# Rotary exchange of halves on the DMA engines, in a fused decoder layer on eight cores

### Which function is being tuned?

```python
def rope(t, positions):
    half = HEAD_DIM // 2                       # 32
    ang = positions.astype(jnp.float32)[..., None] * inv_freq
    cos = jnp.cos(ang)[:, :, None, :]
    sin = jnp.sin(ang)[:, :, None, :]
    t1, t2 = tf[..., :half], tf[..., half:]
    out = jnp.concatenate([t1 * cos - t2 * sin, t2 * cos + t1 * sin], axis=-1)
    return out.astype(t.dtype)

q = rope(proj[..., :o0].reshape(b, s, N_Q_HEADS, HEAD_DIM), positions)
k = rope(proj[..., o0:o1].reshape(b, s, N_KV_HEADS, HEAD_DIM), positions)
scores = jnp.einsum('bnqhgd,bnkhd->bnhgqk', qb, k_band) * (HEAD_DIM ** -0.5)
```

### What was edited?

The matmuls with `p32` and `p64` go. ScalarE asks for four transfers per tile, each moving 32 partitions of `tmpb` to the neighbouring 32 of a new tile `tmps`; the sign moves into a column of constants that VectorE's second multiply takes in place of the scalar. `kB` is written by two transfers of 64 partitions that SyncE asks for. Both rings, `tmpb` and `tmps`, have two tiles. VectorE's rotary steps come two slots later than before (k) or two later relative to each query's projection, queries sit in slots 3, 4, 6, 8 in place of 3, 5, 7, 9, and the convolution's steps move by one slot.

```diff
-    put(3, "kP", H)
-    put(4, "kB", H)
+    put(2, "swap", ("k", H), 512)
+    put(5, "kR", H)
+    put(6, "kB", H)
     for c in range(4):
-        put(3 + 2 * c, "q", H, c)
-        put(5 + 2 * c, "qP", H, c)
+        k = (3, 4, 6, 8)[c]
+        put(k, "q", H, c)
+        put(k + 1, "swap", ("q", H, c), 512)
+        put(k + 4, "qR", H, c)
...
-        put(12 + 8 * c, "xc", H, c)
-        put(13 + 8 * c, "gc", H, c)
-        put(16 + 8 * c, "gb", H, c)
-        put(17 + 8 * c, "y", H, c)
-        put(19 + 8 * c, "ssC", H, c)
+        put(13 + 8 * c, "xc", H, c)
+        put(14 + 8 * c, "gc", H, c)
+        put(17 + 8 * c, "gb", H, c)
+        put(18 + 8 * c, "y", H, c)
+        put(20 + 8 * c, "ssC", H, c)
...
-    FIXED = {"khalo": 7, "khaloP": 4, "khaloB": 7, "k": 3, "v": 4, "kP": 5, "kB": 7,
-             ("q", 0): 6, ("qP", 0): 3, ("q", 1): 5, ("qP", 1): 7, ("q", 2): 6, ("qP", 2): 5, ("q", 3): 7, ("qP", 3): 6}
+    FIXED = {"khalo": 7, "k": 3, "v": 4, ("q", 0): 6, ("q", 1): 5, ("q", 2): 7, ("q", 3): 6}
...
-        def perm(key, src, n, mat, after):
...
-            e.matmul(ps[:, b, 0:n], lhsT=mat, rhs=src, start=True, stop=True).then_inc(
-                *pe_full.tick(("bank", key), ("tbread", key)))
...
         def rope_copy(key, n):
             t = tmpb[r_tb.take(key)]
             prev = r_tb.prev(key)
-            for s in seen.need(("bank", key), ("tbread", (prev[0] + "P", *prev[1:])) if prev is not None else None):
+            for s in seen.need(("bank", key), ("swapped", prev) if prev is not None else None):
...
+        def swap(key, n):
+            i, prev = r_tb.of(key), r_tb.prev(key)
+            for s in seen.need(("tb", key), ("t2", prev) if prev is not None else None):
+                e.wait_ge(*s)
+            for r in range(4):
+                e.dma_start(out=tmps[i][32 * r:32 * r + 32, 0:n], in_=tmpb[i][32 * (r ^ 1):32 * (r ^ 1) + 32, 0:n]).then_inc(
+                    *s_sw[i].tick(("swapped", key)))
...
-        def rope(key, permed, n, t0, dst, pre, after, *names):
+        def rope(key, n, t0, dst, pre, after, *names):
...
+            for s in seen.need(("swapped", key)):
+                e.wait_ge(*s)
+            e.scalar_tensor_tensor(out=t2[:, 0:n], in0=w[:, 0:n], scalar=sign, in1=sinT[:, t0:t0 + n],
+                                   op0=ALU.mult, op1=ALU.mult).then_inc(*dve_rope.tick(("t2", key)))
...
+        def load_kB(H, halo):
+            lo, hi = (0, HALO) if halo else (128, 640)
+            name = (H, -1) if halo else (H,)
+            for s in seen.need(("kA", *name), *([] if halo else [("Sdone", H - 1), ("carry", H)])):
+                e.wait_ge(*s)
+            for r in range(2):
+                e.dma_start(out=kB[64 * r:64 * r + 64, lo:hi], in_=kA[64 - 64 * r:128 - 64 * r, lo:hi]).then_inc(
+                    *s_kB[halo].tick(("kB", *name)))
```

More of the change, by code:

```diff
@@ L28 @@
 GC_ATT, GC_CONVG, GC_CONVW, GC_INVF = 0, 4, 8, 20
-GC_F1, GC_F2, GC_MIX, GC_XAT, GC_MEM, GC_FIN = 24, 32, 40, 48, 56, 64
-GCOLS = 72
+GC_F1, GC_F2, GC_MIX, GC_XAT, GC_MEM, GC_FIN, GC_SIGN = 24, 32, 40, 48, 56, 64, 72
+GCOLS = 74
 RT = 1152
@@ L333, in plan_half @@
         put(0, "khalo", H)
-        put(1, "khaloP", H)
-        put(2, "khaloB", H)
+        put(1, "swap", ("khalo", H), HALO)
+        put(4, "khaloR", H)
+        put(5, "kBhalo", H)
     put(0, "carry", H)
@@ L354, in plan_half @@
         if H == 0:
-            put(12 + 8 * c, "zhalo", H, c)
-        put(12 + 8 * c, "xc", H, c)
-        put(13 + 8 * c, "gc", H, c)
-        put(16 + 8 * c, "gb", H, c)
-        put(17 + 8 * c, "y", H, c)
-        put(19 + 8 * c, "ssC", H, c)
+            put(13 + 8 * c, "zhalo", H, c)
+        put(13 + 8 * c, "xc", H, c)
[3 more added lines that the diff above has]
+        put(20 + 8 * c, "ssC", H, c)
     for q in range(4):
         put(38 + 2 * q, "hM", H, q)
-    for part, root, bc in ((1, 43, 46), (0, 49, 52)):
+    for part, root, bc in ((1, 44, 47), (0, 49, 52)):
         put(root, "newtonM", H, part)
@@ L404, in build_program @@
     sinks_d = din("sinks_bc", [128, 8])
-    consts_d = din("consts", [128, 3, 128])
+    consts_d = din("consts", [128, 1, 128])
     masks_d = din("masks", [128, 4, 128])
@@ L467, in build_program @@
     sinT = sb("sinT", [128, 640], F32)
-    tmpb = [sb(f"tmpb{i}", [128, 512], BF16) for i in range(3)]
+    tmpb = [sb(f"tmpb{i}", [128, 512], BF16) for i in range(2)]
+    tmps = [sb(f"tmps{i}", [128, 512], BF16) for i in range(2)]
     t1 = sb("t1", [128, 512], F32)
@@ L486, in build_program @@
     gcol = sb("gcol", [128, GCOLS], F32)
-    cbf = sb("cbf", [128, 3, 128], BF16)
+    cbf = sb("cbf", [128, 1, 128], BF16)
     ones = sb("ones", [128, 1], BF16)
@@ L511, in build_program @@
     ps = nc.alloc_psum_tensor("ps", [128, 8, 512], F32)
-    identb, p32, p64 = (cbf[:, i, :] for i in range(3))
+    identb = cbf[:, 0, :]
     tF, tM = Tiles(tf_addr, tf_size), Tiles(tm_addr, tm_size)
@@ L538, in build_program @@
     s_h2 = [sig(f"h2_stored{i}", 16) for i in range(4)]
+    s_sw = [sig(f"swapped{i}", 16) for i in range(2)]
+    s_kB = [sig(f"kB_landed{i}", 16) for i in range(2)]
     s_cs = sig("cos_sin_landed", 16)
@@ L557, in build_program @@
     dve_out = sig("dve_bank_evicted")
-    every = [*s_const, *s_tF, *s_tM, *s_xst, *s_hF, *s_hst, *s_hM, *s_h2, s_cs, s_csh, s_pos, *s_tab, *s_prod,
+    every = [*s_const, *s_tF, *s_tM, *s_xst, *s_hF, *s_hst, *s_hM, *s_h2, *s_sw, *s_kB, s_cs, s_csh, s_pos, *s_tab, *s_prod,
              pe_full, act_gate, act_norm, act_out, act_prob, act_tab, dve_const, dve_ffn, dve_norm, dve_rope,
@@ L577, in pick @@
         return B.of(key)
-    r_xs, r_sq, r_sg, r_sm, r_tb = Ring(3), Ring(2), Ring(2), Ring(16), Ring(3)
+    r_xs, r_sq, r_sg, r_sm, r_tb = Ring(3), Ring(2), Ring(2), Ring(16), Ring(2)
     r_soft, r_pf, r_pb, r_pT = Ring(4), Ring(2), Ring(3), Ring(2)
@@ L806, in VO_unit @@
                   ("bank", key), ("tileread", ("xoR", h)), ("vxfree",))
-        def perm(key, src, n, mat, after):
-            b = open_bank(key, FIXED[key[0] if key[0] != "qP" else ("qP", key[2])])
-            for s in seen.need(after):
-                e.wait_ge(*s)
-            e.matmul(ps[:, b, 0:n], lhsT=mat, rhs=src, start=True, stop=True).then_inc(
-                *pe_full.tick(("bank", key), ("tbread", key)))
         def khalo(H):
@@ L987, in pe_program @@
                     khalo(*a)
[L988 to L991, removed]
                 elif kind == "k":
                     k_unit(*a)
[L994 to L997, removed]
                 elif kind == "v":
@@ L1001, in pe_program @@
                     q_unit(*a)
-                elif kind == "qP":
-                    perm(("qP", *a), tmpb[r_tb.of(("q", *a))][:, :], 512, p32, ("tb", ("q", *a)))
                 elif kind == "zhalo":
@@ L1151, in act_program @@
                     cast(*a)
+                elif kind == "swap":
+                    swap(*a)
                 elif kind == "kx":
@@ L1188, in act_program @@
                     rope_copy(("q", *a), 512)
[L1189 to L1194, removed]
                 elif kind == "zhalo":
@@ L1349, in tables @@
                     *dve_rope.tick(("ang", i, w)))
-        def rope(key, permed, n, t0, dst, pre, after, *names):
-            for s in seen.need(("bank", key), ("bank", permed), *after):
+        def rope(key, n, t0, dst, pre, after, *names):
+            for s in seen.need(("bank", key), ("tb", key), *after):
                 e.wait_ge(*s)
-            a, b = ps[:, B.of(key), 0:n], ps[:, B.of(permed), 0:n]
-            e.scalar_tensor_tensor(out=t1[:, 0:n], in0=a, scalar=pre, in1=cosT[:, t0:t0 + n],
+            w = tmps[r_tb.of(key)]
+            sign = gcol[:, GC_SIGN + (pre != 1.0):GC_SIGN + (pre != 1.0) + 1]
+            e.scalar_tensor_tensor(out=t1[:, 0:n], in0=ps[:, B.of(key), 0:n], scalar=pre, in1=cosT[:, t0:t0 + n],
                                    op0=ALU.mult, op1=ALU.mult).then_inc(*dve_rope.tick(("free", key)))
-            e.scalar_tensor_tensor(out=t2[:, 0:n], in0=b, scalar=pre, in1=sinT[:, t0:t0 + n],
-                                   op0=ALU.mult, op1=ALU.mult).then_inc(*dve_rope.tick(("free", permed), ("t2", key)))
+            for s in seen.need(("swapped", key)):
+                e.wait_ge(*s)
+            e.scalar_tensor_tensor(out=t2[:, 0:n], in0=w[:, 0:n], scalar=sign, in1=sinT[:, t0:t0 + n],
+                                   op0=ALU.mult, op1=ALU.mult).then_inc(*dve_rope.tick(("t2", key)))
             for s in seen.need(("t2", key)):
@@ L1526, in dve_program @@
                         carry(H)
-                elif kind == "khaloP":
+                elif kind == "khalo":
                     H, = a
@@ L1532, in dve_program @@
                     e.tensor_copy(out=vtok[:, 0, :], in_=ps[:, B.of(key), 128:256]).then_inc(*dve_out.tick(("vtok", H, -1)))
-                    rope(key, ("khaloP", H), HALO, 0, kA[:, 0:HALO], 1.0,
+                elif kind == "khaloR":
+                    H, = a
```

(17 more changed lines are left out.)

### What did one profiled run look like?

How to read it: one execution, slowest core, us unless ns; L and a number is a source line. 1 busy time by engine, 2 the same in 40 slices (tenths; PEclk the granted TensorE clock), 3 DMA queues, 4 the chain that set the end, 5 groups by cost and what they waited for, 6 DMA issues and landing times.

```text
span 2723.0 us, 46426 instructions; the slowest of 8 cores (2713.7 to 2723.0 us)
## 1 busy us (share of the span) xinstructions
PE 2638.7 (97%) x15594; PEld 1310.3 (48%) x15594; DVE 1543.0 (57%) x3250; ACT 801.4 (29%) x1782; POOL 354.0 (13%) x699
## 2 busy tenths in 40 slices
PE   6999999999999999999999999999999999999997
PEld 3554444454455445544544455445544544454443
DVE  4643466456744774566447645774576656555334
ACT  2223233232332333233322223333232422332011
POOL 2111111111111011111111111111101110111000
PEclk9999999999999999999999999999999999999999
DMA  8888897567976858887489647693865795446542
GB/s 178 131 159 144 184 184 165 110 134 162 186 173 143 154 109 194 168 184 141 105 178 222 125 100 162 156 232 90 166 119 121 207 214 119 84 107 151 124 84 83
DMA packets 159477, 405.21 MB, mean 149 GB/s; under 512 B 13840, under 2 KB 19600, under 8 KB 159248
## 3 DMA queue, kind: packets, MB, share of 16 engines
q0 software_dynamic: 68288, 235.14, 49.7%
q1 hardware_dynamic: 90960, 167.11, 20.2%
HBM read 548.05 MB, written 55.71 MB: 222 GB/s over the span
## 4 chain that ended last, share of the span: by engine, by line
PE 92%; DVE 3%; DMA 2%; issue 2%; ACT 0%; POOL 0%; DVEq 0%; SPq 0%; POOLq 0%; ACTq 0%
PE ps L687 42%; PE ps L679 41%; PE ps L945 4%; PE ps L742 1%; DVE uF L1289 1%; DMA vo<-stage 1%; PE ps L883 1%; DMA xst<-h 1%; PE ps L920 1%; PE ps L755 1%; PE ps L909 1%; PE ps L897 1%; DVE hF L1301 1%; DMA hF<-x 0%; PE ps L813 0%
## 5 line engine op out<-in xcount | busy, mean ns | idle before, releaser
L687 PE MATMUL ps<-uF,wt 128*128 128x512 bf16 x5632 | 1291.1, 380 | 20.2 <-DVE sg L1235 8.4
L687 PEld LDWEIGHTS ps<-uF,wt 128*128 128x128 bf16 x5632 | 540.3, 98 | 651.2 <-issue 41.4
L679 PE MATMUL ps<-act,wt 128*128 128x512 bf16 x2816 | 634.2, 380 | 0.1
L1044 ACT ACTIVATE sg<-ps 128x512 f32<-128x512 f32 (+1 forms) x374 | 216.4, 579 | 966.1 <-PE ps L687 878.8
L679 PEld LDWEIGHTS ps<-act,wt 128*128 128x128 bf16 x2816 | 270.1, 98 | 312.1 <-issue 4.6
L1235 DVE SCALAR_TENSOR_TENSOR sg<-sg,ps 128x512 f32<-128x512 f32 (+1 forms) x374 | 247.2, 661 | 238.4 <-ACT sg L1044 237.2
L1261 DVE SCALAR_TENSOR_TENSOR hF<-ps,hF 128x512 f32<-128x512 f32 x256 | 176.7, 691 | 289.2 <-PE ps L679 271.8
L1245 DVE TENSOR_TENSOR act<-sg,ps 128x512 bf16<-128x512 f32 x352 | 242.1, 688 | 133.6 <-PE ps L687 115.9
L679 PE MATMUL ps<-uM,wt 128*128 128x512 bf16 x1024 | 245.0, 382 | 15.0 <-DVE mx L1580 11.1
L1654 POOL DMA_DIRECT2D wt<-w_ffn_in x176 | 96.3, 552 | 681.6 <-PE ps L679 271.9
L679 PEld LDWEIGHTS ps<-uM,wt 128*128 128x128 bf16 x1024 | 95.7, 98 | 136.3 <-issue 31.8
(11 more groups left out here) (179 smaller groups left out, 2140.2 us busy)
## 6 DMA issues: line engine op xcount, KB each, us to landing
wt<-w_ffn_in POOLq DMA_DIRECT2D x176, 512.0 KB, 9.9
wt<-w_ffn_out POOLq DMA_DIRECT2D x64, 512.0 KB, 7.5
xst<-h SPq DMA_DIRECT2D x56, 512.0 KB, 16.0
xst<-x SPq DMA_DIRECT2D x48, 512.0 KB, 8.5
hF<-x SPq DMA_DIRECT2D x32, 512.0 KB, 19.9
wt<-w_cx POOLq DMA_DIRECT2D x32, 512.0 KB, 10.8
h<-hF SPq DMA_DIRECT2D x16, 1024.0 KB, 14.2
wt<-w_mo POOLq DMA_DIRECT2D x32, 512.0 KB, 9.0
```

What stands on the lines that cost most here:

```text
L679: m = e.matmul(out, lhsT=a, rhs=b, start=i == 0, stop=i == len(pairs) - 1)
L687: m = e.matmul(out, lhsT=a, rhs=b, start=i == 0, stop=i == len(pairs) - 1)
L1044: e.activation(out=t[:, 0:n], in_=ps[:, B.of(unit), 0:n], func=AF.Tanh, scale=0.5).then_inc(*act_gate.tick(("sg", unit)))
```

### How fast was the old version?

| | before |
|---|---|
| median of 3 runs | 2725.38 us (2725.06 to 2726.68) |
| the profiled execution's own time | 2724.5 us |
| its span, slowest core | 2723.0 us (cores from 2713.7) |
| granted TensorE clock, by core | 0.993 to 0.995 |
| TensorE matmul busy | 2638.7 us (97%) |
| VectorE busy | 1543.0 us (57%) |
| ScalarE busy | 801.4 us (29%) |
| GpSimd busy | 354.0 us (13%) |
| chain that ended last | PE 92%, DVE 3%, DMA 2%, issue 2% |

### What was predicted before the run?

The prediction took TensorE (97% busy, 92% of the chain) as the bound: 2725.4 us less 10.7 for the permutations plus 4 for waits is 2718.7 us. It predicted 2718.5 us, range 2711 to 2735 us.

### Faster or slower?

Slower: a run takes 1.9% more time than it did.

| | before | after |
|---|---|---|
| median of 5 runs | 2726.61 us (2725.06 to 2726.99) | 2776.71 us (2774.69 to 2778.95) |
| ratio to before, 95% interval | | 1.0187 (1.0173 to 1.0201) |
| profiled execution, spans by core | 2713.7 to 2723.0 us | 2758.8 to 2775.2 us |
| granted TensorE clock, by core | 0.993 to 0.995 | 0.988 to 0.991 |
| TensorE matmuls, cores with a full record | 15594 | 15544 |

The account below looks back on a forecast made before the run.

Parts of the forecast that it names:

- TensorE bounds it, and the permutations are worth 10.7 us: TensorE, 97% busy: dropping 48 permutation matmuls at 0.21 us (10.1 us) and one 0.6 us wait saves some 10.7 us.
- 2 us of ScalarE per exchange, which the three banks ride over: ScalarE's requests: 2 us per exchange, some FFN activations a microsecond later; TensorE's three FFN banks ride over most of it.
- VectorE asks three slots after the issue, at least 5.5 us; the transfers should usually take less: VectorE's wait for exchanged halves: asked for at least 5.5 us after issue, transfers usually sooner, stragglers where DMA engines are full.
- Take off 4 us for waits: Gain reduced by 4 us for waits on the exchange, half a microsecond per half tile.
- The strongest way to slower, 2740 us: Landings after 8 us or more stall VectorE or ScalarE, FFN banks stay full: perhaps 25 us less the gain; slower, 0.22.

### Why was the prediction wrong?

**The main cause.** The exchange is asked for by ScalarE and awaited by VectorE, each in its own order, with only two buffers for it. From first request to last landing it took 8.2 us in the median and up to 13.0 us. VectorE stood idle for 41 us a core in front of such landings, FFN gates stood behind it, and TensorE, with three FFN banks, ran dry. When VectorE alone was kept from waiting, with every request and transfer still in place, the kernel took 2734.28 us, against 2776.71 us with the wait: 42 of 50 us. Without any transfers of the exchange, in the same slots, it took 2721.42 us. Most of what lies between these last two is a second path: ScalarE stands before a landing because of the two buffers, then asks for four transfers, the FFN's gate comes late, so does VectorE's first rotary multiply, and TensorE waits for the bank that this multiply sets free. Those waits were 9.5 us a core with VectorE kept from waiting, none without transfers, 1.2 us with a third buffer and 0.6 us with one request in place of four.

**"TensorE bounds it, and the permutations are worth 10.7 us": right in size, not reached.** 50 matmuls went. With the same slots and no transfers of the exchange, the kernel was 4.4 us below before (ratio 0.9972, 0.9943 to 1.0002), not 10.7. On the mean of the cores TensorE's idle time rose by 3.1 us there and the time at the lower clock cost 4.1 us more; 10.1 less those is 2.9, and the mean span fell by 3.0 us. The prediction had counted nothing for the other slots and for k's heads by transfers, which no run tells apart.

**"2 us of ScalarE per exchange, which the three banks ride over": nearly right.** It took 2.5 us (four requests of 0.61 us), and there were 41 exchanges, not the 33 that the prediction counted in one place (it has 40 full ones in another). With those requests kept, and neither ScalarE's copy nor VectorE's multiply waiting for a landing, the time was 2726.64 us, 5.2 us above the kernel with none, inside the intervals. Where ScalarE's copy waits as well, the requests lengthen the second path above.

**"VectorE asks three slots after the issue, at least 5.5 us; the transfers should usually take less": this step failed.** It had two faults. The duration was put below 5.5 us, but the quickest transfer took 1.8 us and the median one 6.1 us, and the tile is there only when the fourth has landed, whose request goes out 1.9 us behind the first: 8.2 us in the median. In the third half tile the first packet of k's exchange moved only 4.1 us after its request (2.1 to 4.2 us in the seven halves behind the first, slowest core); what holds it back there, no run shows. The Trainium skill, "DMA: Bandwidth & Descriptors", section "Issuing engines are not separate DMA queues", says that transfers asked for by ScalarE, SyncE and GpSimd run on the same 16 DMA engines and interleave; the trace fits that, for the exchange moves 5.3 MB of 411.5 MB and still lands in 8 us where the DMA engines had a share of 0.93 (the 29 us at the head of that half tile). And three slots were taken as a fixed lead, where the lead shrinks with every delay: with two buffers ScalarE may ask for a tile's exchange only when VectorE has read the tile two before (at the third query tile of that half, ScalarE was idle for 5.22 us before its next activation: half of it waiting for that read, half asking for the four transfers), so a late landing makes the next request late. The prediction had named that two exchanges of each half wait for VectorE's multiply, and put no time on it. A third buffer for each, with the weight ring as it was, took the kernel to 2753.93 us.

**"Take off 4 us for waits": off by more than a factor of ten.** TensorE's idle time rose by 42.8 us, and on top of that 14.0 us were lost through the clock, for which the prediction had no term (3.1 and 4.1 us of these were there without the exchange's transfers too). It had none either for TensorE's waits for the bank of the first query tile, 11.4 us of the idle time. In the third half tile, 0.3 us behind 2.41 us of idle time, the granted clock fell to 1.2 GHz, and matmuls started 0.43 us apart instead of 0.22. The Trainium skill, "TensorE: Matmul & The Clock Gate", section "What's actually happening", describes the array's clock as throttled by default and released by activity; the trace agrees, with 14.0 us more lost at 1.2 GHz where there was more idle time.

**"The strongest way to slower, 2740 us": the mechanism was the right one, its size too small.** It named VectorE or ScalarE standing in order before landings of 8 us and more. It put 25 us on it, less the gain. Its own words would have given more: 3 us for most of 40 exchanges is over 60 us. The measured idle time with the clock came to 57 us. Slower by over 0.2% had a chance of 0.22 where the trace of before already held a warning: transfers of 64 KB, from HBM, that SyncE asked for landed 11 us later, in the median.

```profile
cosT<-costab SPq DMA_DIRECT2D x32, 64.0 KB, 11.0
sinT<-sintab SPq DMA_DIRECT2D x32, 64.0 KB, 11.3
```

### What carries over to other kernels?

Before moving work from a busy engine to a transfer, count from the first request to the last landing under this kernel's own traffic, then ask who waits for it in order and what stands behind it on that engine; late landings cost nothing clear of the noise when neither the reader nor the copy waited for them, but 41 us of VectorE's waits came with 29 us more of TensorE's idle time and 9 us more lost to the clock, since VectorE also frees TensorE's banks. Ask for the transfer in as few requests as it allows (the kernel with one request moved the bytes without exchanging the halves; no run has the exchange itself in one), and give it more than two buffers, for two tie the request to the read two tiles before. When a buffer is added, look at what memory it takes from: a median that hardly moves can be two effects that cancel.

### What did the runs show of the hardware?

- A request by ScalarE for 32 partitions of 1 KB took 0.61 us of its sequencer in the median, and one for 128 partitions 0.47 us: here it went by requests and not by bytes. One request in place of four was worth 26 us (2751.18 against 2776.71 us).
- SBUF to SBUF transfers of 32 KB landed between 1.8 and 9.9 us after their request (slowest core), and one of 128 KB in a single request between 2.0 and 11.1 us. The Trainium skill, "DMA: Bandwidth & Descriptors", section "Anatomy of one DMA — SWDGE (gpsimd) path", puts the fixed cost of a transfer that GpSimd asks for near 2.0 us; the quickest here, asked for by ScalarE, is close to that with 1.8 us, and the median, 6.1 us, was three times as long.
- 0.3 us after TensorE came back from 2.41 us of idle time the granted clock fell to 1.2 GHz: its eight matmuls took 3.30 us instead of 1.89, in a stretch of 15.4 us with a granted clock of 0.89. Behind an idle time of 2.08 us, elsewhere on the same core, it did not fall.
